# An encoder layer on eight cores: who subtracts the weight remainders, who normalises the input, and how two rows reach 128 partitions

**Profiler page.** One profiled execution on the slowest core, in us unless ns is written; L12 is line 12 of the kernel. 1 busy time (PEld: TensorE's weight loads), 2 busy tenths in 40 slices (PEclk: granted clock), 3 DMA queues, 4 the chain that ended last, 5 costly groups with the idle time before them and its releaser, 6 DMA issues.

```text
span 537.0 us, 7670 instructions; the slowest of 8 cores (533.7 to 537.5 us)
## 1 busy us (share of the span) xinstructions
PE 452.7 (84%) x3049; PEld 345.0 (64%) x3049; DVE 314.5 (59%) x510; ACT 125.3 (23%) x229; POOL 126.3 (24%) x79
## 2 busy tenths in 40 slices
PE   0268979997997869987999798996997988899993
PEld 0268979987997659977996576753775632533431
DVE  3894865887777685678668756575564631200002
ACT  0415474453234420140013001231202100021100
POOL 0645631453234560142006500040000000000000
PEclk9999978998999698989999799797999978999997
DMA  7961511321124020142107999357322799999991
GB/s 205 272 230 32 146 40 47 111 71 49 40 80 137 20 79 1 40 120 78 40 1 212 296 338 329 100 215 225 127 96 101 201 331 292 332 330 333 337 316 33
DMA packets 24594, 85.73 MB, mean 160 GB/s; under 512 B 2848, under 2 KB 3232, under 8 KB 24560
## 3 DMA queue, kind: packets, MB, share of 16 engines
q1 hardware_dynamic: 24560, 85.25, 50.0%
HBM read 84.72 MB, written 0.26 MB: 158 GB/s over the span
## 4 chain that ended last, share of the span: by engine, by line
PE 56%; DVE 20%; issue 15%; ACT 4%; DMA 2%; POOL 1%; SPq 0%; POOLq 0%; DVEq 0%; ACTq 0%
PE ps L973 22%; PE ps L772 15%; PE ps L829 9%; DVE cacc L1385 4%; PE ps L799 3%; DMA xin<-in_xseq 2%; DVE XT L1442 2%; PE ps L950 2%; DVE h_mixed L1312 1%; DVE cacc L1383 1%; DVE XT L1443 1%; PE ps L895 1%; DVE state L1506 1%; DVE X L1444 1%; PE ps L911 1%
## 5 line engine op out<-in xcount | busy, mean ns | idle before, releaser
L772 PE MATMUL ps<-hT,whi 128*128 128x264 f32 x544 | 108.7, 300 | 2.8 <-DVE hT L1362 2.8
L1727 POOL TENSOR_TENSOR low_wst<-wst,whi 128x1024 fp32r<-128x1024 f32 x29 | 72.0, 2494 | 106.8 <-ACT whi L1084 106.8
L772 PEld LDWEIGHTS ps<-hT,whi 128*128 128x128 f32 x544 | 89.0, 199 | 4.1 <-issue 2.1
L772 PE MATMUL ps<-hT,low_wst 128*128 128x264 f32 x272 | 80.1, 294 | 0.0
L1385 DVE SCALAR_TENSOR_TENSOR cacc<-cbuf,col,cacc 128x528 f32<-128x528 f32 x48 | 67.2, 1399 | 1.7
L973 PE MATMUL ps<-X,U 128*128 128x128 f32 (+3 forms) x432 | 52.5, 268 | 14.1 <-DVE X L1444 13.2
L973 PEld LDWEIGHTS ps<-X,U 128*128 128x128 f32 (+3 forms) x432 | 46.3, 179 | 23.0 <-issue 21.7
L772 PEld LDWEIGHTS ps<-hT,low_wst 128*128 128x128 f32 x272 | 54.2, 199 | 0.0
L973 PE MATMUL ps<-Y,XT 128*128 128x128 f32 (+1 forms) x352 | 46.7, 287 | 0.7 <-issue 0.5
L973 PEld LDWEIGHTS ps<-Y,XT 128*128 128x128 f32 (+1 forms) x352 | 43.3, 200 | 2.5 <-issue 1.6
L799 PE MATMUL ps<-hT,whi 128*128 128x256 f32 (+1 forms) x96 | 34.4, 372 | 0.9 <-ACT cbuf L1114 0.9
(11 more groups left out here) (263 smaller groups left out, 715.6 us busy)
## 6 DMA issues: line engine op xcount, KB each, us to landing
wst<-in_wstream SPq DMA_DIRECT2D x66, 512.0 KB, 8.9
more_kv<-in_wstream SPq DMA_DIRECT2D x25, 512.0 KB, 10.4
more_h<-in_wstream SPq DMA_DIRECT2D x24, 512.0 KB, 10.2
more_whi<-in_wstream SPq DMA_DIRECT2D x18, 512.0 KB, 17.1
more_work<-in_wstream SPq DMA_DIRECT2D x8, 512.0 KB, 15.3
more_att<-in_wstream SPq DMA_DIRECT2D x6, 512.0 KB, 13.9
more_ktok<-in_wstream SPq DMA_DIRECT2D x4, 512.0 KB, 12.9
xin<-in_xseq SPq DMA_DIRECT2D x3, 512.0 KB, 13.2
```

The costliest lines, as they stand in the source:

```text
L772: mm = nc.tensor.matmul(dst, w, v[:, k, at:at + n], start=start and m == 0, stop=stop and m == 2)
L1727: nc.gpsimd.tensor_tensor(low_block(b), raw_block(b), whi[:, b % RING, :].bitcast(F32), ALU.subtract).then_inc(w_lo, 1)
```

**Timings so far.**

- three runs: 545.36, 543.25, 545.01 us; median 545.01 us
- the profiled execution: 539.89 us; span of its slowest core 537.5 us, of all cores 533.7 to 537.5 us
- busy share of the span: PE 84%, DVE 59%, POOL 24%, ACT 23%
- mean granted TensorE clock: 0.930 to 0.941 over the cores
- memory traffic of a core: 85.73 MB, mean 160 GB/s

**Reference program.**

```python
h = concatenate([lead_zeros(48), meta(16), x(512)])          # 1024 channels
h = layernorm(h, ln_in_g, ln_in_b)
proj = h @ w_in + b_in          # aq, ak, av | gq, gk, gv, gz, gb, ga | mga, mgb
ya = sliding_window_sink_attention(aq, ak, av)               # 16 heads, 4 KV heads
qkv = silu(causal_depthwise_conv(concat(gq, gk, gv), conv_w))  # 4 taps
yb = chunked_gated_delta_rule(l2norm(q), l2norm(k), v, beta, log_a)  # 8 heads of 128
yb = rmsnorm(yb) * norm_g * silu(gz)
mix = (sigmoid(mga) * (ya @ w_branch_a) + sigmoid(mgb) * (yb @ w_branch_b)) @ w_out + b_out
h = layernorm(ALPHA * h + mix, ...)
h = layernorm(ALPHA * h + swiglu(h @ w_ffn_in) @ w_ffn_out, ...)
```

**Modification.** All 29 weight remainders are subtracted by DVE, none by POOL: `split_lo` moves from POOL's stream to DVE's, with the same semaphores. The gain and offset rows come as one DMA of 8 KB into one partition (`ln_raw`), issued first; PE multiplies them by a column of ones (four matmuls of 1x128 by 1x512) into PSUM, ACT copies them into `lnrow`. All five input tiles are finished on DVE; ACT's `scale_tile` and POOL's `add_offset` go, and one semaphore `normed` replaces two. DVE's order at the start is written anew.

```diff
@@ sync
+            sp.dma_start(ln_raw[:], rows[R_LNIN:R_LNIN + 2, :].unsqueeze(0)).then_inc(ln_raw_landed, 16)
             for j in range(2):
                 sp.dma_start(xin[:, 0, GW * j:GW * (j + 1)], ...
-            for j in range(2):
-                sp.dma_start(lnrow[:, j, :], rows[R_LNIN + j].partition_broadcast(P)).then_inc(lnrow_landed[j], 16)
             sp.dma_start(cst[:, C_IDENT, :], consts[:, C_IDENT, :]).then_inc(ident_landed, 16)
@@ tensor
+            pe.wait_ge(ln_raw_landed, 16)
+            pe.wait_ge(ones_ready, 1)
+            for r in range(2):
+                for h in range(2):
+                    mm = nc.tensor.matmul(ps[:, 2 * r + h, :], ones_row[:], ln_raw[:, r, GW * h:GW * (h + 1)],
+                                          start=True, stop=True)
+                mm.then_inc(filled[2 * r], 1)
             pe.wait_ge(ident_landed, 16)
@@ scalar
+            for r in range(2):
+                wait_filled(act, "ln", r)
+                nc.scalar.activation(lnrow[:, r, :], ln_view(r), ACT.Copy).then_inc(taken[2 * r], 1)
             hi_of_input(0)
-            scale_tile(1)
...
-            if not on_vector(3):
-                scale_tile(3)
@@ vector
+            def split_lo(b):
+                if b >= B_GROUPS:
+                    return
+                dve.wait_ge(w_hi, b + 1)
+                nc.vector.tensor_tensor(low_block(b), raw_block(b), whi[:, b % RING, :].bitcast(F32),
+                                        ALU.subtract).then_inc(w_lo, 1)
...
-            for i in range(FIRST_HALF):
+            for i in range(2):
                 input_stats(i)
-                if i == 0:
-                    dve.wait_ge(lnrow_landed[0], 16)
-                gain_tile(i)
-                if i == 0:
-                    dve.wait_ge(lnrow_landed[1], 16)
-                if on_vector(i):
-                    finish_tile(i)
-                if i == 1:
-                    lo_of_input(0)
-            for i in range(1, FIRST_HALF):
-                lo_of_input(i)
-            input_stats(3)
...
+            for i in range(2):
+                for r in range(2):
+                    if i == 0:
+                        wait_taken(dve, "ln", r)
+                    if r == 0:
+                        gain_tile(i)
+                    else:
+                        finish_tile(i)
+            lo_of_input(0)
+            input_stats(MIXED)
+            gain_tile(MIXED)
+            finish_tile(MIXED)
+            lo_of_input(1)
+            split_lo(0)
+            lo_of_input(MIXED)
+            split_lo(1)
+            for i in range(FIRST_HALF, NIN):
+                input_stats(i)
+                gain_tile(i)
+                finish_tile(i)
+            split_lo(2)
+            for i in range(FIRST_HALF, NIN):
+                lo_of_input(i)
+            for b in range(1 + KV_AHEAD, RING):
+                split_lo(b)
@@ vector, at the end of each step of the list
+                done = block_done(what, at)
+                if done is not None:
+                    split_lo(done + RING)
@@ gpsimd
-            for i in range(FIRST_HALF):
+            for i in range(NIN):
                 norm_power(i)
-                if not on_vector(i):
-                    add_offset(i)
-            for b in range(1 + KV_AHEAD):
-                split_lo(b)
...
-                done = block_done(what, at)
-                if done is not None:
-                    split_lo(done + RING)
```

More of the change, by code:

```diff
@@ L306, in add @@
         count[bank] += 1
+    for r in range(2):
+        add(2 * r, "ln", r)
     for i in range(NIN):
@@ L442, in build @@
         lnrow = at_norm("lnrow", [P, 2, D])
+        ones_row = at_norm("ones_row", [1, P])
         at_conv = Region(place["stage"], place["q_own"])
@@ L448, in build @@
         ba_cols = at_conv("ba_cols", [16, NT])
+        ln_raw = sb("ln_raw", [1, 2, D], place["cbuf"])
         at_work = Region(WORK, END)
@@ L495, in build @@
         x_landed = {i: sem(f"x_landed{i}") for i in range(1, NIN)}
-        lnrow_landed = [sem(f"lnrow_landed{j}") for j in range(2)]
+        ln_raw_landed = sem("ln_raw_landed")
+        ones_ready = sem("ones_ready")
         rows_landed = sem("rows_landed")
@@ L632, in per_head @@
             return t.unsqueeze(2).to_broadcast([c, 4, w])
-        def on_vector(i):
-            return i not in (1, FIRST_HALF)
         def norm_tile(i):
@@ L646, in norm_tile, with ln_view @@
             return own_[:, :], own_[:, :], P, rows_sb[:, at:at + 2]
-        def normed_before(i):
-            return sum(on_vector(m) == on_vector(i) for m in range(i))
-        def wait_normed(eng, i):
-            eng.wait_ge(normed_by_vector if on_vector(i) else normed_by_pool, normed_before(i) + 1)
+        def ln_view(r):
+            return ps[:, 2 * r:2 * r + 2, :].rearrange("p b t -> p (b t)")
         def input_banks(i):
@@ L752, in _ @@
                 if b == RAW + KV_AHEAD:
-                    wait_normed(sp, MIXED)
+                    sp.wait_ge(normed, MIXED + 1)
                     for h in range(2):
@@ L859, in turn_input @@
                 at, c = TILES[i]
-                wait_normed(pe, i)
+                pe.wait_ge(normed, i + 1)
                 wait_free(pe, "hT", i)
@@ L1084, in split_hi @@
                 nc.scalar.activation(whi[:, b % RING, :], raw_block(b), ACT.Copy).then_inc(w_hi, 1)
-            def scale_tile(i):
-                _, dst, c, _ = norm_tile(i)
-                act.wait_ge(gained, i + 1)
-                act.wait_ge(rstd_ready, i + 1)
-                nc.scalar.activation(dst, dst, ACT.Identity, scale=rstd[:c, i:i + 1]).then_inc(scaled, 1)
             def hi_of_input(i):
@@ L1589, in attention @@
                     nc.vector.reciprocal(arec[:], atot[:]).then_inc(arec_ready, 1)
+            nc.vector.memset(ones_row[:], 1.0).then_inc(ones_ready, 1)
             step(nc.vector.memset(half[:], 0.5))
@@ L1596, in _ @@
             tell(nc.vector.memset(minus_half[:], -0.5), powers_ready, 1)
-            for i in range(FIRST_HALF):
+            for i in range(2):
                 input_stats(i)
-                if i == 0:
-                    dve.wait_ge(lnrow_landed[0], 16)
-                gain_tile(i)
-                if i == 0:
-                    dve.wait_ge(lnrow_landed[1], 16)
-                if on_vector(i):
-                    finish_tile(i)
-                if i == 1:
-                    lo_of_input(0)
-            for i in range(1, FIRST_HALF):
-                lo_of_input(i)
-            input_stats(3)
-            gain_tile(3)
-            if on_vector(3):
-                finish_tile(3)
-            input_stats(4)
-            gain_tile(4)
-            finish_tile(4)
-            lo_of_input(3)
-            lo_of_input(4)
+            for i in range(2):
+                for r in range(2):
+                    if i == 0:
[14 more added lines that the diff above has]
+                input_stats(i)
+                gain_tile(i)
+                finish_tile(i)
+            split_lo(2)
+            for i in range(FIRST_HALF, NIN):
+                lo_of_input(i)
+            for b in range(1 + KV_AHEAD, RING):
+                split_lo(b)
             step(nc.vector.memset(cbuf[:, :, 0:CONV_K - 1], 0.0))
@@ L1720, in convolve_queries @@
                     ins.then_inc(q_conv, 1)
-            def split_lo(b):
-                if b >= B_GROUPS:
-                    return
-                pool.wait_ge(w_hi, b + 1)
-                nc.gpsimd.tensor_tensor(low_block(b), raw_block(b), whi[:, b % RING, :].bitcast(F32),
-                                        ALU.subtract).then_inc(w_lo, 1)
             pool.wait_ge(powers_ready, 1)
-            for i in range(FIRST_HALF):
+            for i in range(NIN):
                 norm_power(i)
-                if not on_vector(i):
-                    add_offset(i)
-            for b in range(1 + KV_AHEAD):
-                split_lo(b)
-            for i in range(FIRST_HALF, NIN):
-                norm_power(i)
-                if not on_vector(i):
-                    add_offset(i)
-            for b in range(1 + KV_AHEAD, RING):
-                split_lo(b)
             for what, *at in steps:
```

10 lines of the change are left out of this document (2 added, 8 removed).

**Estimate beforehand.** TensorE bounds the kernel, waiting for DVE, whose passes POOL's splits stretch. -5.0 - 7.8 - 4.7 - 1.2 + 0.7 = -18.0 from the profiled 539.89 gives 521.9; adding 5.1 to reach the median gives 527.0, range 518 to 540.

**Effect.** Faster: a run takes 3.4% less time than it did.

The changed kernel takes 525.60 us (median of 6 runs, 523.68 to 528.36) against 544.93 us (6 runs, 541.00 to 545.59) for the kernel before: ratio 0.9664, 95% interval 0.9626 to 0.9703. The forecast was 527.0. The profiled execution took 525.61, its slowest core (core 7) a span of 523.4. Set against the profiled execution of before (539.89) that is 14.3 less, against the medians 19.3: the profiled execution of before was quicker than each of these six runs. Ratios with an interval leave out executions in which the cores of a die were disturbed, and medians count them, so where few executions are left the two can differ.

A forecast was written before the change was run, and what follows sets the result against it.

The forecast's parts named there:

- rival C: Whole kernel: DMA or ACT, not POOL, stretches DVE, so splits only add work; slower by 10, 555 us; chance 0.06.
- the new wait before block 2: At the start, TensorE waits 3.0 us for the third split, queued on DVE behind tiles 3 and 4.
- the decays' wait: TensorE's 3.0 us wait for DVE before the decays' products would go to about nothing, with no room to spare.
- T1: At the start, the time tile 1 lands and its statistics can begin: taken as 9.0 us, range 7 to 9.6.
- part 3: Beside `kv` 8 and 9: X ready 1.4 us earlier, a pause of 1.5 that keeps the clock up; 4.7 us gained.
- start, to kv0: Up to TensorE's second pass over the blocks: earlier tiles and DVE's new order bring it from 46.88 to 41.9, gaining 5.0.
- decays, kv0 to kv4: At the decays: the 3.0 us wait goes and the clock then holds, giving 3.3 and 1.5 more; 7.8 us together.
- gain 2: The start's gain, instead of 5.0 us, if the new pause also halves TensorE's clock.
- rival A: Whole kernel: pauses shrink but the clock still falls, at the start, decays or `kv` 8; 534 to 538 us, chance 0.28.
- Blocks 17 to 22: Late blocks: vtok 1.2 us earlier, clock falling as now; DVE's splits against less stretching cost 0.7, range 0 to +3.
- The rest moves along whole: After 240 us nothing is split and POOL's few operations stay put, so no further gain or loss.
- three clock stretches: Clock at the start, behind the decays and beside `kv` 8: two or three as counted, 519 to 532 us, chance 0.55.

The follow-up runs named there:

- Experiments 3 and 7: The first: the changed kernel with all splits back on POOL, 548.63 us. The second: the kernel before with only the new gain and offset rows, 550.26 us.
- experiment 2: The kernel before with all 29 splits on DVE and nothing else changed: 534.62 us, beside 534.77 for the whole change on that chip.
- exp. 5: The changed kernel with its first three splits back on POOL: 535.35 us, against 551.38 for the kernel before.
- exp. 4: The changed kernel with the decays' small products spread in four groups among `kv` 4: 530.28 us, beside 534.77 for the changed kernel.
- exp. 6: The changed kernel with the last six splits (blocks 23 to 28) back on POOL: 536.99 us, against 551.38 for the kernel before.
- experiment 9: The changed kernel unaltered, run again on a third chip: 525.13 us, ratio 0.9683 to the kernel before.
- experiment 1: The changed kernel unaltered, run again for a second trace: 534.77 us against 552.83 for the kernel before, ratio 0.9689.

**Why the prediction was right, and where it wasn't.**

**The mechanism held.** POOL's subtraction was what stretched DVE's passes: 1399 ns became 769, and 7.89 us became 1.28, with DMA and ACT working as before. Experiments 3 and 7 bring the stretched pass back with POOL's splits, experiment 2 removes it with nothing else changed. So rival C is out. The Trainium skill (SBUF — State Buffer, section Who interferes with whom) has it that a DVE instruction with both inputs in SBUF contends with a GpSimd instruction that reads SBUF; the accumulations (L1385 before), `h_mixed` and XT have two such inputs, and the trace agrees, with 1399 against 769 ns for the accumulations. The first tap (L1383), which reads one tile, was stretched in the trace of before too: 2.34 and 3.67 us where it takes 0.49.

**Single steps that held** (core 7): a split on DVE 1.25 forecast, 1.22 measured; tile 1's statistics 9.0 and 9.03; the rows' products 6.9 and 7.19 us; first products 25 and 25.68; the new wait before block 2 3.0 and 2.9; second pass 41.9 and 42.64; the decays' wait "about nothing" and none; X of chunk 0 1.5 and 1.2; vtok about 3 and 2.7. DVE's busy time was forecast near 310 and is 300.0, as about 52 us of stretching went (314.5 + 35.2 + 2.6 - 300.0), not 42. Three of the prediction's own sums are slightly off: its pieces put TensorE at block 2 at T1 + 24.6 (not 24.4) and the second pass at T1 + 32.7 (not 32.85), and those of part 3 add up to 1.9 (not 1.4), where 1.7 was measured. None of them changes the forecast by more than 0.5 us.

**The sum was put together of terms that missed in both directions.** By the marks (medians of the cores):

```
                        forecast   measured   shown by
start, to kv0             -5.0       -2.3     -5.1 without the wait for the third split (exp. 5)
decays, kv0 to kv4        -7.8       -4.7     -7.7 with the products spread (exp. 4)
kv4 to kv8                 0         +0.4
kv8 to kv15               -4.7       -3.6
kv15 to k2                -0.5       -3.7     2.5 of it is lost again (exp. 6)
k2 to the end              0         -0.4     differs by execution
whole span               -18.0      -15.0
```

(A median of differences isn't the difference of medians, so the column adds up to 14.3.)

*The start.* The step that failed is that the new pause of 3.0 us would cost only itself. It lowers the clock on six of eight cores, and what is left of the gain is 2.3, near the "gain 2" that the prediction gave for that case. It had this as a part of rival A, and its own reading of the earlier trace rows was that a pause of about 3 us costs more than itself; the sum put the clock behind the new pause at nothing without a reason. The rows of core 7 alone would hide the miss, as it is one of the two cores on which the clock held. The clock isn't all of it: the first products start at 25.7 to 26.9 us over the cores where 25 was forecast, and on cores 6 and 7 the second pass starts at 43.8 and 42.6, against 44.6 to 45.5 on the others and 41.9 forecast. The Trainium skill's rule (TensorE: Matmul & The Clock Gate, Part 1) that an idle array falls to half rate spoke for such a loss; the rows of cores 0 to 5 (means of 0.51 to 0.89) agree with it, those of cores 6 and 7 (1.00) don't.

*The decays.* That the wait of 3.0 would go was right. Wrong was "then the clock should hold": in the trace of before the fall came behind a pause, and I took the pause to be its cause. The narrow products were enough by themselves, here on all eight cores. L892 took 4.30 us, not 3.3, and the next stretch ran at 0.50. Experiment 4 gives the missing 3.0 us, so the term of 7.8 was rightly sized for a cause that the change removed only by half. The rest of rival A's list (DVE late for the decays, part 3's pause) did not come about.

*Beside `kv` 8 and 9.* The clock held behind a pause of 1.2, as forecast. Core 7 gains 4.2 from kv8 to kv15: 1.7 from X, 0.9 from a wait for `kv_rest` that is gone too, and 1.6 for the clock, where I had 3.3. I had counted the whole low stretch as lost; a matmul at half clock costs nothing where DVE's chain sets the end, which may be the difference. The kernel before has a case for it in its own trace: on cores 1, 2, 4 and 6 the mean clock in 112 to 140 is 0.94 and not 0.88 (3.4 us less at the lower level), and their segment is shorter by 1.1 to 1.3 us, not by 1.7.

*Blocks 17 to 22.* The largest error. I had added what single DVE operations gain and lose there, came to 0.5, and took it that the clock falls behind vtok as before. On core 7 this segment is 5.6 shorter: vtok 0.5, the wait for `kv_rest` (1.2) gone, X 1.6, a new wait of 1.05, and 3.4 for the clock. The stretch behind vtok on core 7, in the kernel before and under it in the changed one (columns as above):

```profile
174.00:178.00 4.00, 1.42 (x7) 1.21 (x8) 2.87 (x3) 1.63 (x3) 4.00 (x2) 0.80 0.16 64
178.00:182.00 4.00, 3.92 (x18) 2.58 (x16) 2.53 (x3) 0.00 (x0) 0.64 (x1) 0.50 0.00 0
182.00:186.00 4.00, 4.00 (x20) 3.65 (x19) 3.05 (x7) 2.75 (x6) 1.56 (x2) 0.50 0.00 0
186.00:190.00 4.00, 4.00 (x19) 2.53 (x19) 2.18 (x6) 2.99 (x4) 3.90 (x4) 0.92 0.03 6
```

```profile
162.00:166.00 4.00, 3.01 (x21) 2.42 (x22) 2.63 (x5) 0.00 (x0) 0.00 (x0) 0.94 0.04 13
166.00:170.00 4.00, 4.00 (x22) 3.55 (x21) 3.12 (x8) 3.03 (x6) 1.37 (x2) 0.63 0.00 0
170.00:174.00 4.00, 4.00 (x21) 2.57 (x20) 2.69 (x6) 2.61 (x4) 3.90 (x4) 1.00 0.00 0
```

By these means the clock was low for 10.2 us (1.6 + 4 + 4 + 0.6) and is low for 3.4 (0.5 + 2.9); half the difference is the 3.4. The pause was 3.2 and is 2.7.

Core 7 isn't typical here either. On cores 0 to 4 this first low stretch is as long as before: on core 0 the mean is 0.63 over 14 us in both kernels (174 to 188, and 162 to 176), about 10 us low in each. What they gain is the second stretch, 3.4 us instead of 6.8, and the third, which is gone (experiment 6 shows both on core 0), and they gain less, 3.3 to 3.6 us on cores 0 to 4 and 5.1 to 5.6 on cores 5 to 7. Common to all is how long the clock is low behind the pauses of this segment, for which I had no term at all. That the six late splits decide over the second and third stretch is shown by experiment 6; what decides the length of the first isn't.

*The rest.* "The rest moves along whole" holds for the gain and not for its parts: k3 to s6 gained 2.6, s6 to s7 1.0, and the last segment lost 4.1, each by where the clock was low. kv4 to kv8 lost 0.4 in the same way: cores 4 to 7 show means of 0.83 to 0.85 in 84 to 92, cores 0 to 3 1.00. And the profile accounts for 15 of the 19.3 us between the medians; the 5 us by which the runs of before exceed their profiled execution lie in executions without a trace.

*The number.* The forecast came near by luck, as errors in both directions met. It had asked for at least two of its three clock stretches as counted; the one beside `kv` 8 held, the one behind the decays was saved by half and the start brought a new one, so by the prediction's own conditions the time should have been nearer to rival A's 534 to 538. What made up for it is the term of blocks 17 to 22. The sum was too large: of -18.0 terms of 2.7, 3.1 and 1.1 us did not come and one of 3.2 came on top, and the profiled executions differ by 14.3. The 5.1 us that I then added, to go from before's profiled execution to its median, did not apply: the profiled execution of after is at its own median (525.61 and 525.60). 521.9 was 3.7 too low, and 527.0 is 1.4 too high.

**What to carry to other kernels.**

Before two engines share a job, look in the timeline at what the one's instructions take beside the other's: here 72.0 us of splits on idle POOL cost DVE 30.3 us in its 48 accumulations alone (67.2 less 36.9), and the kernel 16.5 us by k2 (experiment 2). Price a new pause of TensorE with the clock behind it, and check it on every core and not only on the slowest one. Two edits that each gain at the same place needn't add: run each alone, and look for the wait that one brings the other (the third split, worth 2.8 us at the second pass when it stays on the idle engine).

**What the runs showed of the hardware.**

- During a row of 30 recorded matmuls of 8 columns (4.30 us, no pause ahead or behind) the clock fell, to 0.50 in the next 4 us, between stretches of 0.82 and 0.83. It did so on 41 of 48 cores in six traces with such a row. Among wide matmuls the same products leave the clock at 1.00 on eight cores of eight (24.8 against 27.8 us), in three traces.
- The same pause of 2.0 to 3.1 us lowered the clock on six cores and left it on two, in one execution of one program. The two that held had waited longest (2.9 and 3.1 us); in the trace of experiment 9 four cores held, two behind 1.6 and 1.7 us and two behind 3.1, and in that of experiment 1 one at 1.00, behind 3.0. All that fell had waited 1.8 to 2.6 us, so the pause's length alone doesn't decide it.
- With POOL's splits beside it one pass of DVE took 7.89, 7.88, 3.24 or (without them) 1.28 us: it was long where POOL's first split had begun before the pass, and short where DVE was in a pass when POOL began.
- In some executions a pair of neighbouring cores shows a mean clock of 0.81 over long stretches, with TensorE busy: cores 0 and 1 of experiment 1 in 440 to 500 us, cores 6 and 7 of the same trace in 60 to 64. The last segment was 62.2 to 68.9 us long (median of the cores) with nothing changed there, mostly by the clock; on cores 6 and 7 of experiment 9 TensorE also waited 2.0 to 2.3 us for weights in it.
